# Moving the sample's weighing behind the turns and the output tiles ahead of them, in a hybrid attention and pooling layer

## The edit

TensorE's order from sample's scores to the last output tile changes: output tiles 0 to 5 are taken in twos ahead of sample's turn and of turns 4 and 5, tile 7 comes ahead of turn 7, sample's weighing and the weighings of pairs 2 and 3 follow turn 7, and sample's transpose back and tile 6 come last. ScalarE's copies are put in the same order, with the exponentials of head 5 ahead of the copy of sample's turn. GpSimd's first product at the start waits for VectorE's low part of the first x piece.

```diff
@@ TensorE
             sample_scores()
             scores(2)
             scores(3)
-            out_pool((0,))
+            out_pool((0, 1))
             sample_turn()
-            out_pool((1,))
+            out_pool((2, 3))
+            turn(4)
+            out_pool((4, 5))
+            turn(5)
+            turn(6)
+            out_pool((7,))
+            turn(7)
             sample_weigh()
-            out_pool((2,))
-            turn(4)
-            out_pool((3,))
-            turn(5)
-            out_pool((4,))
-            turn(6)
-            turn(7)
-            out_pool((5,))
+            weigh(2)
+            weigh(3)
             sample_back()
             out_pool((6,))
-            weigh(2)
-            weigh(3)
-            out_pool((7,))
@@ ScalarE
             exps(4)
+            exps(5)
             act.wait_ge(ts_mm, 1)
             copy(pts[:, 0:CACHE], turned(0, 0, CACHE)).then_inc(ts_put, 1)
-            exps(5)
-            act.wait_ge(pvs_mm, 1)
-            copy(weighed_s[:, :], ps[:, 5, 0:P]).then_inc(weighed_put, 1)
             exps(6)
             turned_put(4)
             exps(7)
             turned_put(5)
             turned_put(6)
             turned_put(7)
+            act.wait_ge(pvs_mm, 1)
+            copy(weighed_s[:, :], ps[:, 5, 0:P]).then_inc(weighed_put, 1)
+            put_heads(2)
+            put_heads(3)
             act.wait_ge(back_mm, 1)
             for e in range(2):
                 own = ps[rows(e), 0, 0:P].rearrange("p (j r) -> p j r", j=PAIRS)[:, :, OWN_S * e:OWN_S * (e + 1)]
                 copy(mix[rows(e), 0:PAIRS, 0:OWN_S], own).then_inc(sample_put, 1)
-            put_heads(2)
-            put_heads(3)
             load_table(ACT.Sqrt)
@@ GpSimd
             for k in range(KT):
                 pool.wait_ge(first_x_in[k] if k < FIRST_KS else x_in[k], 16)
+                if k == 0:
+                    pool.wait_ge(x_first_low, 1)
                 pool.tensor_scalar(xg_own[:, k, :], x_raw[:, k, 0:U_COLS], vec[:, G_PRE, k:k + 1], 1.0, ALU.mult, ALU.mult).then_inc(own_gained, 1)
```

## The computation

```python
def trunk_layer(x, p, mixer, ...):
    h = rmsnorm(x, g_mix_pre)
    qkvu = jnp.einsum("btd,de->bte", h, w_in)          # 1024 -> 4 x 512
    attn, pool, state = mixer(q, k, v, u)              # 8 heads of 64; pooling groups of 128
    mix = jnp.einsum("bte,ed->btd", jnp.concatenate([attn, pool], axis=-1), w_out)
    x = x + rmsnorm(mix, g_mix_post)
    hf = jnp.einsum("btd,df->btf", rmsnorm(x, g_ff_pre), w_ff1)
    ff = jnp.einsum("btf,fd->btd", jnp.square(jax.nn.relu(hf)), w_ff2)
    x = x + rmsnorm(ff, g_ff_post)
    gate = jax.nn.sigmoid(jnp.einsum("btd,de->bte", x, w_ple_gate))
    x = x + rmsnorm(gate * jnp.einsum("btp,pd->btd", p, w_ple), g_ple_post)

def band_attention(q, kb, vb, qpos, kpos, kvalid, rel_bias):
    s = jnp.einsum("bnqhd,bnkhd->bnhqk", q, kb) * ATTN_SCALE
    s = jnp.where(kvalid, s + bias, NEG_INF)
    return jnp.einsum("bnhqk,bnkhd->bnqhd", softmax(s), vb)
```

## The kernel as it stood

| | |
|---|---|
| time, median of 3 (lowest, highest) | 261.92 us (261.4, 262.2) |
| the profiled execution: time, span | 261.37 us, 259.3 us |
| span of the eight cores | 258.2 to 259.3 us |
| PE, PEld, DVE, ACT, POOL busy | 98%, 93%, 34%, 26%, 11% |
| granted TensorE clock, by core | 0.996 to 1.0 |
| PE's waits for ScalarE's x (L534) | 1.0 us in total, 2 times, longest 0.7 |
| VectorE's low part of the first x piece (L1064, 128x276), from 4.88 us | 0.50 us |
| GpSimd's first product (L1345), from 4.50 us | 0.53 us |
| the same low part of the second x piece, from 9.48 us | 0.51 us |

### Profiler output for the unedited kernel

How to read it: one execution, slowest core, us unless ns; L and a number is a source line. 1 busy time by engine, 2 the same in 40 slices (tenths; PEclk the granted TensorE clock), 3 DMA queues, 4 the chain that set the end, 5 groups by cost and what they waited for, 6 DMA issues and landing times.

```text
span 259.3 us, 4864 instructions; the slowest of 8 cores (258.2 to 259.3 us)
## 1 busy us (share of the span) xinstructions
PE 253.1 (98%) x2089; PEld 241.4 (93%) x2089; DVE 87.9 (34%) x198; ACT 66.7 (26%) x131; POOL 29.4 (11%) x43
## 2 busy tenths in 40 slices
PE   8899999999999999999999999999999999999993
PEld 7678889999899969999999999999999999999992
DVE  3699691017362065039051000000000000026554
ACT  3597370012140466421102000000000000014142
POOL 3049100003900000200700000000000000000000
PEclk9999999999999999999999999999999999999999
DMA  7999899878079129999999999999999999100002
GB/s 134 275 319 305 288 280 310 250 210 231 15 235 273 45 52 248 321 317 342 330 332 336 303 312 338 353 332 330 335 300 317 325 355 336 75 0 0 3 0 83
DMA packets 22100, 61.87 MB, mean 239 GB/s; under 512 B 4128, under 2 KB 6688, under 8 KB 21824
## 3 DMA queue, kind: packets, MB, share of 16 engines
q1 hardware_dynamic: 21792, 61.41, 75.3%
q10 hardware_dynamic: 288, 0.16, 0.2%
HBM read 60.30 MB, written 1.26 MB: 237 GB/s over the span
## 4 chain that ended last, share of the span: by engine, by line
PE 91%; DMA 3%; DVE 2%; SPq 1%; issue 0%; ACT 0%; DVEq 0%
PE ps L699 33%; PE ps L842 22%; PE ps L580 6%; PE ps L480 4%; PE ps L481 4%; PE ps L482 4%; DMA x_raw<-x_t 3%; PE ps L547 2%; PE ps L543 2%; PE ps L550 2%; PE ps L640 2%; PE ps L629 2%; PE ps L611 1%; PE ps L764 1%; PE ps L501 1%; DVE prob L1159 1%
## 5 line engine op out<-in xcount | busy, mean ns | idle before, releaser
L699 PE MATMUL ps<-xg,w_raw 128*128 128x132 f32 x592 | 70.6, 276 | 0.0
L699 PEld LDWEIGHTS ps<-xg,w_raw 128*128 128x128 f32 x592 | 68.4, 190 | 0.1
L842 PE MATMUL ps<-hid,w_raw 128*128 128x132 f32 x512 | 61.2, 276 | 0.0
L842 PEld LDWEIGHTS ps<-hid,w_raw 128*128 128x128 f32 x512 | 59.3, 190 | 0.0
L1281 DVE SCALAR_TENSOR_TENSOR hr<-ps,rf 128x264 f32<-128x264 f32 x16 | 6.7, 432 | 73.0 <-PE ps L699 72.5
L1021 ACT ACTIVATE hid<-hr 128x264 f32<-128x264 f32 x16 | 6.6, 423 | 74.9 <-DVE hr L1281 74.9
L480 PE MATMUL ps<-xs,w_part 128*128 128x336 f32 x64 | 20.6, 322 | 0.0
L481 PE MATMUL ps<-xs,w_part 128*128 128x336 f32 x64 | 20.3, 317 | 0.0
L482 PE MATMUL ps<-xs,w_part 128*128 128x336 f32 x64 | 20.2, 316 | 0.0
L580 PE MATMUL ps<-xg_own,w_raw 128*128 128x132 f32 (+1 forms) x128 | 16.3, 289 | 0.0
L580 PEld LDWEIGHTS ps<-xg_own,w_raw 128*128 128x128 f32 x128 | 16.2, 190 | 0.0
(11 more groups left out here) (151 smaller groups left out, 286.2 us busy)
## 6 DMA issues: line engine op xcount, KB each, us to landing
w_raw<-w_stream SPq DMA_DIRECT2D x94, 512.0 KB, 18.6
bias<-bias_p SPq DMA_DIRECT2D x8, 320.0 KB, 5.0
x_raw<-x_t SPq DMA_DIRECT2D x6, 346.0 KB, 10.5
v_raw<-w_stream SPq DMA_DIRECT2D x4, 256.0 KB, 6.6
v_raw<-w_stream SPq DMA_DIRECT2D x2, 512.0 KB, 10.4
kc<-cache_k SPq DMA_DIRECT2D x1, 1024.0 KB, 8.9
vc<-cache_v SPq DMA_DIRECT2D x1, 1024.0 KB, 11.9
xa<-x_t SPq DMA_DIRECT2D x1, 528.0 KB, 15.0
```

What stands on the lines that cost most here:

```text
L699: mm = pe.matmul(out, w[:, k, :], right(k), start=(first and k == ks[0]), stop=(last and k == ks[-1]), skip_group_check=shared)
L842: mm = pe.matmul(out_at(1, m), w[:, k, :], hid[:, KT * c + k, :], start=(opens and k == 0), stop=(closes and k == KT - 1), skip_group_chec ...
```

## Forecast, written ahead of the run

TensorE was taken to bound the kernel: 2.9 us idle ahead of tile 7, then 6.16 us of steps, end the stage at 111.2 against 109.0 us; the 2.2 us loss gives 264.1 us, range 262.5 to 265.6.

## On the chip

Run time went up by 1.6%.

The change makes the kernel slower: 266.18 us (median of 4, 265.5 to 266.63) against 262.06 us (median of 4) of the kernel before, run beside it. The ratio is 1.0158, interval 1.0122 to 1.0194. The forecast was 264.1 us with a range of 262.5 to 265.6; the direction holds, and the loss is nearly twice the one forecast, 4.1 against 2.2 us.

The account below looks back on a forecast made before the run.

Parts of the forecast that it names:

- TensorE bounds the stage, and reaches tile 7 at 102.1 us: From 95.53, the end of tile 0, TensorE goes step to step through 6.59 us of work and reaches tile 7 at 102.1.
- The weights' landing at 105.05 us, and 2.9 us of idle time: Tile 7's weights, issued no earlier than before, land 7.6 us after issue, at 105.05, so TensorE idles 2.9 us.
- What stands behind the wait, priced at 6.16 us with TensorE at full clock: Tile 7, a turn, sample's weighing, both weighings, the transpose back and tile 6 take 6.16 us after the wait.
- The sum: The stage ends at 111.2 us against 109.0 before, a loss of 2.2 us with its saved waits already counted.
- The two gaps, some 0.7 us, that the new order saves: TensorE's waits in the old order, saved by the new one: some 0.7 us, already counted in the 2.2 us loss.
- The stages behind give nothing back: The stages behind this one are TensorE's alone, so none of the 2.2 us lost is regained there.
- The loads that wait for sample's weighing stay off the path: Loads waiting for sample's weighing, now later, come behind ten queued ones and stay off the path; no time counted.
- Nothing at the start: GpSimd's product moves off VectorE's first piece, 0.50 us beside it against 0.51 for the second without; nothing counted.
- The way to the other side, weights that land near 102 us: Strongest rival: tile 7's weights land near 102 us, the two gaps are saved, time 261.2 us; no separate chance given.

## Afterwards

### Why the direction was right and the size wrong

**Main cause.** The change takes output tile 7 ahead of the last turn, and TensorE reaches it at about 102 us, while its weights land at about 105.5 us. TensorE idles 3.57 us on the slowest core, and its granted clock then falls to half on some cores, the slowest among them, which costs 1.6 us more there. With the weight loads of tiles 6 and 7 issued ahead of the biases that hold them back, and all else of the change in place, the kernel took 260.65 us; with the loads where they were it took 265.45 to 266.18 us; the kernel before takes 261.49. Moving tile 7 alone in the kernel before gave 265.75 us; 0.38 us of that is another wait, for ScalarE's copy of the last weighing's result, which tile 7 had covered.

**TensorE bounds the stage, and reaches tile 7 at 102.1 us: right.** On the slowest core it was there at 105.64 - 3.57 = 102.07 us. Two small errors cancel: the sum began at the end of tile 0's row, 95.53, though with tile 1 right behind it tile 0 takes only 1.00 us from 94.36 (both took 1.90 after the change), and it left out some 0.15 us by which the last turn's row outlasts its step.

**The weights' landing at 105.05 us, and 2.9 us of idle time: right in kind, short in size.** They landed at 105.5 us on core 1, and the idle time on cores 0 to 7 was 1.6, 3.6, 2.8, 3.3, 3.0, 3.5, 2.2 and 3.2 us. The forecast took one core's landing from one execution. The slowest core sets the time, so the latest of eight landings counts; that is 0.6 us of the miss. The same execution of the kernel before had such a landing, at 105.7 us on core 0.

**What stands behind the wait, priced at 6.16 us with TensorE at full clock: the step that failed.** The prediction took tile 7, the turn, the three weighings, the transpose back and tile 6 from rows at full clock, and never asked what the clock does after three microseconds of idle time. From tile 7's start to the weighings' took 3.04 us on a core that kept its clock and 4.66 us on the slowest one, where the granted clock was 0.57 and 0.58 in the two stretches of 2 us that followed the wait. With part of the idle time filled by 12 products of ones the weights came as late, the mean clock stayed at 0.996 or more on every core and the time was 263.98 us, against 265.45 us for the change run beside it. That the clock fell after the wait and cost 1.6 us on the slowest core is shown by the two cores of one execution; that the filling alone took off 1.5 us rests on three runs from 263.72 to 266.14 us. The 263.98 us are close to the 264.1 us forecast, which left the clock out, but in part by luck, since the forecast also had the weights 0.6 us earlier.

**The sum.** The stage, up to the end of tile 6, was forecast to end at 111.2 us. On the slowest core it ended at 112.79 + 0.90 = 113.7 us: 0.6 us from the later landing, 1.6 from the clock and 0.3 from the somewhat longer steps between tile 7 and the weighings. Against the 109.0 us at which the stage ended before, that is 4.7 us later; the spans of the two slowest cores differ by 4.4 us and the times by 4.1. Where these last 0.3 to 0.6 us went stays open.

**The two gaps, some 0.7 us, that the new order saves: right on seven cores.** Before, TensorE took 1.40 us from tile 0 to the next step and 1.10 us from tile 5 to the transpose back (94.36 to 95.76, 103.45 to 104.55), where a tile takes 0.90: 0.7 us in all. With the weights of tiles 6 and 7 issued early the stretch from tile 0 to the first embedding product took 21.15 us on seven cores, against 21.92 us before, 0.77 us less. On the slowest core it took 21.62 us, behind a new wait for a maximum. The time fell by 0.84 us, in an interval that just reaches no difference. In the change the gain is swallowed by the wait.

**The stages behind give nothing back: right.** With TensorE kept busy for 5.80 us ahead of tile 7 by 26 products of ones the kernel took 266.70 us, 6.05 us more than with the weights of tiles 6 and 7 issued early and no wait.

**The loads that wait for sample's weighing stay off the path: right.** The slowest core waited for weights once only, 3.57 us ahead of tile 7.

**Nothing at the start: right.** The kernel before with nothing but GpSimd's new wait at the start took 261.29 us against 261.49, ratio 0.9989.

**The way to the other side, weights that land near 102 us: came about on one core only.** In the profiled execution of the change core 0 started tile 7 at 102.79 us after a wait of 1.64 us, kept its clock and had a span of 259.2 us, as before. The others started it from 103.52 to 105.64 us, and the slowest core sets the time.

### What to carry to other kernels

Before a step is moved forward on a busy engine, look up when each of its inputs lands now, on the slowest of the cores, even where nobody waits for it yet: the slack that it had doesn't show in any list of waits. The transfer can often be moved with the step; here two loads issued ahead of two biases turned 1.0158 into 0.9965. Where a new wait of TensorE comes to two or three microseconds, as here, count the cost of a stretch at half clock behind it: with the slowest of eight cores setting the time, one core that is hit is enough, and in all eight runs of the change the slowest was one.

### What the runs showed of the hardware that wasn't expected

The length of the wait didn't decide whether the clock fell. In the change's first profiled execution cores with waits of 2.2, 3.2, 3.3 and 3.6 us show a mean clock of 0.991 to 0.994, and cores with 1.6, 2.8, 3.0 and 3.5 us show 0.997 to 0.999. With tile 7 alone moved, waits of 1.88 and 1.96 us were enough on two cores, while one of 2.54 us left the clock at 1.00. Which cores are hit changes from run to run, but in each of the change's eight runs the slowest core was one with a fallen clock (0.987 to 0.994), so the median moves with it. The stretch at the lower clock varies too: the same steps took 4.66 us on the slowest core of one execution and 5.69 us on that of another, against 3.04 us at full clock. With products of ones ahead of tile 7 no core's mean clock was under 0.996 in any of seven runs; in the profiled one with the shorter filling up to 1.1 us of idle time was left.

Such a wait isn't the only thing that goes with a lower clock on a single core. One of the 16 runs of the kernel before behind the 261.49 us, at 264.4 us, has a core at 0.991, and one run with the two loads issued early, at 265.99 us, has one at 0.986. What lowered it there no trace shows.
